# Memory norms' factors made beside other products, and feed-forward activations placed at another address

**Profile.** The page is one execution under the profiler, slowest core; times in us unless marked ns, Lnnn a source line. Parts: engine busy times, 40 slices in busy tenths (PEclk is TensorE's granted clock), DMA queues, the critical chain, the costliest instruction groups (busy, mean ns, idle before and its releaser), DMA issues.

```text
span 3224.1 us, 35390 instructions
## 1 busy us (share of the span) xinstructions
PE 3016.8 (94%) x14000; PEld 2446.1 (76%) x14000; DVE 1642.7 (51%) x2781; ACT 1251.2 (39%) x2072; POOL 128.2 (4%) x116
## 2 busy tenths in 40 slices
PE   7988998999989899989999898999999987999999
PEld 6766777788866778777888676778888865788887
DVE  6663555434456554554334576554434457554342
ACT  4565434323235554343222444434423323343141
POOL 1001000000010000000000100000000012000000
PEclk8998999999988999999999898999999987999999
DMA  3112311332221123113332122321232222123222
GB/s 124 39 33 86 108 56 53 105 98 92 97 68 39 37 73 112 59 52 99 98 97 93 65 95 77 104 79 47 91 102 94 98 98 85 40 86 101 95 96 81
DMA packets 78357, 261.99 MB, mean 81 GB/s; under 512 B 8944, under 2 KB 15472, under 8 KB 77552
## 3 DMA queue, kind: packets, MB, share of 16 engines
q1 hardware_dynamic: 77472, 258.25, 24.6%
q10 hardware_dynamic: 720, 1.48, 0.1%
HBM read 257.59 MB, written 2.10 MB: 81 GB/s over the span
## 4 chain that ended last, share of the span: by engine, by line
PE 79%; DVE 12%; ACT 5%; issue 2%; DMA 1%; POOL 0%; DVEq 0%; ACTq 0%; SPq 0%; POOLq 0%
PE bank L1038 21%; PE bank L1041 21%; PE bank L1039 21%; PE bank L1153 3%; PE bank L1169 3%; DVE w_lo L1510 2%; DVE xT L1549 2%; PE bank L1160 2%; PE bank L1033 2%; PE bank L1035 2%; PE bank L1034 2%; PE bank L1076 2%; DVE in_lo L1538 1%; PE bank L1062 1%; DVE wide L1546 1%
## 5 line engine op out<-in xcount | busy, mean ns | idle before, releaser
L1510 DVE TENSOR_TENSOR w_lo<-stage,w_hi 128x1024 fp32r<-128x1024 f32 (+3 forms) x480 | 579.5, 1214 | 976.6 <-ACT w_hi L1196 974.9
L1038 PE MATMUL bank<-in_hi,w_hi 128*128 128x512 f32 (+1 forms) x2400 | 945.9, 394 | 28.4 <-DVE w_lo L1510 11.0
L1041 PE MATMUL bank<-in_lo,w_hi 128*128 128x512 f32 (+1 forms) x2400 | 932.1, 388 | 20.5 <-DVE in_lo L1538 13.8
L1039 PE MATMUL bank<-in_hi,w_lo 128*128 128x512 f32 (+1 forms) x2400 | 929.0, 387 | 0.0
L1196 ACT ACTIVATE w_hi<-stage 128x1024 fp32r<-128x1024 f32 (+3 forms) x480 | 492.7, 1034 | 1008.3 <-PE bank L1041 940.9
L1038 PEld LDWEIGHTS bank<-in_hi,w_hi 128*128 128x128 f32 x2400 | 463.3, 193 | 127.7 <-issue 22.1
L1041 PEld LDWEIGHTS bank<-in_lo,w_hi 128*128 128x128 f32 x2400 | 461.1, 192 | 120.6 <-DVE in_lo L1538 23.3
L1039 PEld LDWEIGHTS bank<-in_hi,w_lo 128*128 128x128 f32 x2400 | 463.1, 193 | 92.2 <-issue 4.7
L1038 PE MATMUL bank<-h_hi,w_hi 128*128 128x512 f32 x864 | 340.8, 394 | 0.0
L1041 PE MATMUL bank<-h_lo,w_hi 128*128 128x512 f32 x864 | 339.8, 393 | 0.0
L1039 PE MATMUL bank<-h_hi,w_lo 128*128 128x512 f32 x864 | 337.7, 391 | 0.0
(11 more groups left out here) (261 smaller groups left out, 3095.8 us busy)
## 6 DMA issues: line engine op xcount, KB each, us to landing
stage<-weights_dram SPq DMA_DIRECT2D x446, 512.0 KB, 3.5
mem_stage<-memT_dram SPq DMA_DIRECT2D x48, 128.0 KB, 2.7
stage<-weights_dram SPq DMA_DIRECT2D x16, 256.0 KB, 2.5
stage<-weights_dram SPq DMA_DIRECT2D x10, 384.0 KB, 3.0
stage<-weights_dram SPq DMA_DIRECT2D x8, 416.0 KB, 3.1
xT<-xT_dram SPq DMA_DIRECT2D x4, 512.0 KB, 7.5
v_mem<-memT_dram SPq DMA_DIRECT2D x2, 1024.0 KB, 4.9
outT_dram<-xT SPq DMA_DIRECT2D x2, 1024.0 KB, 5.1
```

The lines of the kernel that those rows point to most:

```text
L1038: pe.engine.matmul(out, hi[:, j, cols], src_hi[:, p.src0 + c, 0:p.width], start=first, stop=False)
L1039: pe.engine.matmul(out, lo[:, j, cols], src_hi[:, p.src0 + c, 0:p.width], start=False, stop=False)
L1041: mm = pe.engine.matmul(out, hi[:, j, cols], src_lo[:, p.src0 + c, 0:p.width], start=False, stop=last)
L1510: dve.engine.tensor_tensor(t.w_lo[:, r, 0:n], t.stage[:, s, 0:n], t.w_hi[:, r, 0:n].bitcast(F32), ALU.subtract).then_inc(dve.up(sig.w_lo, ...
```

**Old kernel.**

- median of 3 runs: 3234.42 us (3230.95 to 3241.73)
- the profiled execution's own time: 3225.42 us
- its span: 3224.1 us
- mean granted clock of TensorE: 0.955
- PE busy: 3016.8 us (94%)
- DVE busy: 1642.7 us (51%)
- ACT busy: 1251.2 us (39%)
- POOL busy: 128.2 us (4%)
- chain that ended last: PE 79%, DVE 12%, ACT 5%, issue 2%, DMA 1%

**Reference program.**

```python
def rmsnorm(x, g):
    return x * rsqrt(mean(x * x, axis=-1) + EPS) * g

def first_block(x, mem, ...):
    for l in range(2):
        h = rmsnorm(x, g_mix_pre[l])
        # w_in gives q, k, v of three attentions: differential, MLA (by latents), sliding window
        o_a, o_b, o_c = diff_attention(...), mla_attention(...), swa_attention(...)
        x = x + rmsnorm(concat(o_a, o_b, o_c) @ w_out[l], g_mix_post[l])
        xo = cross_attention(rmsnorm(x, g_x_pre[l]), rmsnorm(mem, g_x_mem[l]), ...)
        x = x + rmsnorm(xo, g_x_post[l])
        gate, up = split(rmsnorm(x, g_ffn_pre[l]) @ w_ffn_in[l])
        x = x + rmsnorm((silu(gate) * up) @ w_ffn_out[l], g_ffn_post[l])     # 2816 inner features

def second_block(x, mem_2, ...):
    mem_n = rms_norm(mem_2, mem_norm_g)
    # per layer: a mixer, cross-attention to mem_n,
    x = x + square(relu(rms_norm(x) @ w1)) @ w2                              # 4096 inner features
```

**Modification.** Memory 0's factors are made beside the latent product of layer 0, with the roots and the spread in free steps of the window attention; memory 1's beside the first half of layer 0's feed-forward output product. The whole memory has a buffer of its own, so its load waits for nothing, and VectorE sums the squares instead of GpSimd. The latents' squares get an output buffer of their own. The MLA attention in layer 0 has 17 background steps instead of 37. Two unused buffers (`aside`, 352 and 368 words) in front of `h_hi` move the inner activations of the feed-forward parts so that their address leaves the same remainder by 2048 bytes as the split weights'. The scratch for dynamic DMAs is set to 4096.

```diff
-def mem_factors(s):
-    for i in range(2):
-        s.step("mem_whole", i)
-        yield
-        r = ("mem", i)
-        s.run(r, KD, MEM, ("mem_tok", i), ("mem_rows", i), ["pool"] * KD)
-        yield
-        for c in range(KD):
-            s.step("mem_square", r, i, c)
-            if c % 2:
-                yield
-        yield
-        s.roots(r, (6, 7))
-        yield
-        s.rows(r, (6, 7))
-        yield
+def mem_factors(s, i, banks=None):
+
+    r = ("mem", i)
+    s.run(r, KD, MEM, ("mem_tok", i), ("mem_rows", i), ["dve"] * KD)
+    for c in range(KD):
+        s.step("mem_square", r, i, c)
+        if c % 2:
+            yield
+    s.roots(r, banks)
+    yield
+    s.rows(r, banks)
+    yield
...
     s.phase()
+    if l == 0:
+        s.step("mem_whole", 0)
     s.step("lam", l)
...
     lat = Product(("lat", l), "w_in", l, KD, MIX_LATENT, norm, "in", "lat", blocks=TB, norm=norm)
-    s.run_product(lat)
-    s.background.append(latents(s, l))
+    beside = mem_factors(s, 0, (6, 7)) if l == 0 else iter(())
+    s.run_product(lat, None, beside)
+    s.background += [beside, latents(s, l)]
...
     steps = 17
-    if l == 0:
-        s.background.append(mem_factors(s))
-        steps += 20
     s.background.append(s.mem_job(("mem", 0, l, 0), 0, l, ("g_x_mem", KD * l), "halves", 1))
...
-        s.run_product(p)
+        beside = iter(())
+        if l == 0 and half == 0:
+            s.step("mem_whole", 1)
+            beside = mem_factors(s, 1)
+        s.run_product(p, None, beside)
...
-        self.mem_now = in_rows(self.v_mem, KD)
+        self.mem_now = sb(ctx, "mem_now", [P, KD, MEM])
...
+                    self.lat_squared = sb(heads, "lat_squared", [P, MLA_Q_RANK])
...
+                sb(space, "aside", [P, 352])
                 self.h_hi1 = sb(space, "h_hi", [P, most, S], F32R)
...
+            sb(space, "aside", [P, 368])
             self.h_hi2 = sb(space, "h_hi", [P, most, S], F32R)
...
-                act.engine.activation(t.squares[:, 1, 0:n], t.lat[:, m, a:a + n], ACT.Square,
+                act.engine.activation(t.lat_squared[:, 0:n], t.lat[:, m, a:a + n], ACT.Square,
...
+    def mem_square(r, i, c):
+        add_squares(r, c - 1)
...
-            dve.wait_ge(sig.rooted, ("rows", ("mem", 1)))
+            dve.wait_ge(sig.rooted, ("rows", ("mem", p.made)))
...
     def mem_whole(i):
-        sp.wait_before(*everyone)
         if i:
...
-    nc = bacc.Bacc("TRN2", target_bir_lowering=False, num_devices=1)
+    nc = bacc.Bacc("TRN2", target_bir_lowering=False, num_devices=1, dynamic_dma_scratch_size=4096)
```

More of the change, by code:

```diff
@@ L2095, in vector_program @@
                              gate_src=gate_src, head_square=head_square, head_roots=head_roots, head_spread=head_spread,
-                             turn=turn, plain=plain, mem_part=mem_part, lat_norm=lat_norm, lat_turn=lat_turn, lam=lam,
+                             turn=turn, plain=plain, mem_part=mem_part, mem_square=mem_square, lat_norm=lat_norm, lat_turn=lat_turn, lam=lam,
                              attend=attend, square_rows=square_rows, pos_split=pos_split, pos_dist=pos_dist, pos_near=pos_near,
@@ L2122, in chunk @@
         add_squares(n, c)
-    def mem_square(r, i, c):
-        add_squares(r, c)
     def leave_part(tile, part):
@@ L2150, in pool_sum @@
         pool.engine.tensor_copy(new[:, 0:width], now[:, 0:width]).then_inc(pool.up(sig.made_p, ("sum", c, width)), 1)
-    run_steps(schedule, dict(setup=setup, chunk=chunk, mem_square=mem_square, leave=leave_part, pos_near=pos_near,
+    run_steps(schedule, dict(setup=setup, chunk=chunk, leave=leave_part, pos_near=pos_near,
                              pool_sum=pool_sum, phase=pool.phase))
```

**After the run.** New time over old: 0.9912, so faster.

| | before | after |
|---|---|---|
| median | 3238.07 us (3230.95 to 3243.04) | 3207.61 us (3206.00 to 3211.55) |
| ratio | | 0.9912, 95% interval 0.9893 to 0.9931 |
| profiled execution, span | 3224.1 us, clock 0.955 | 3210.2 us, clock 0.953 |

The kernel is faster by 0.88%, 28.5 us of 3238 by the ratio (the two medians are 30.5 us apart). The two profiled executions differ by 13.9 us only: that of before was shorter than all four of its timed runs, that of after the longest of its four. The spans of the profiles are therefore no measure of the change; stages at the same clock are.

What follows compares the result with a forecast made beforehand. Layer 0's MLA attention was taken as bound by a chain over three engines (score matmul, maximum, exponential, transpose), with the norms spliced in. The terms -24 + 6 + 2 - 8 = -24 us gave 3210 us, range 3196 to 3223 us.

Steps and rivals of the forecast that it cites:

- the attention gives back 24 us: Layer 0's MLA attention: taking the memory norms out of its chain gives back about 24 of 24.9 us.
- the control: Layer 1's MLA attention, without norms: 74.3 us from first score matmul to first output transpose, against 99.2 us in layer 0.
- memory 0's norm costs 6 us in its new place: Squares beside the latent product, roots and spread in the window attention, two ScalarE table loads: estimated 6 us together.
- memory 1's norm costs 2 us beside the feed-forward product: Beside the first feed-forward output product, where TensorE never waits, only the sums' matmuls show: some 2 us.
- 10.5 us if the address is the cause of the slower triples, counted as 8: Feed-forward output products: 352 triples of matmuls gain 0.020 us and 512 gain 0.007 us; 8 of 10.5 us counted.
- one fast place and two slow ones: Triples of product matmuls: 0.680 us with in_hi, 0.700 us with block 1's h_hi, 0.687 us with block 2's.
- The way to the other side: Roots delay the latents by 16 us, layer 0's MLA attention gains only 15 us, addresses give nothing: 3235 us.
- the caution on the address: Counting 8 of the address's 10.5 us, as no row shows what sets the difference between triples.

**Why the prediction was right.**

Two changes in one kernel paid, and they add up. With the move of the norms alone it took 0.9951 of the time before, 16 us less; with the new address alone 0.9968, 10 us less; together 0.9912, 28.5 us less, where 26 would be the sum; the difference is within the intervals. The greater part, and the main cause, is that the norms left layer 0's MLA attention, which fell from 99.3 to 77.4 us.

- Forecast: the attention gives back 24 us, with layer 1's attention (74.3 us) as the control. Measured: 21.9 us in the profile of the changed kernel, 25.6 us (99.3 to 73.7 us) in that of the kernel with the move alone. The two differ by the clock, 0.96 and 1.00, at equal work; three more kernels without the norms there took 73.6 to 73.8 us, a fourth 75.4 us. The control was the right one: with the norms gone, layer 0 does what layer 1 does. Of the 25.6 us, 12.2 are less busy time of TensorE (82.3 to 70.1 us) and 13.4 less idle time. Only 14 matmuls fewer are in the stage, so most of the busy time went by the clock, which rose from 0.88 to 1.00 (a score matmul's record was 0.592 us at the median and up to 1.061 us in the kernel before, where the window from 252.70 to 254.70 us has a clock of 0.50, and at most 0.667 us in the kernel with the move alone). It was 0.86 and 0.88 in the two profiles with the norms in this stage and 0.96 to 1.00 in the six without: with the norms in the chain the stage had both more idle time and matmuls at the lower clock. The forecast named squares, sums and roots as what stood in the chain and left out the memory's load, which was exposed for 4.9 us.
- Forecast: memory 0's norm costs 6 us in its new place. Measured: 8.9 us from the first latent matmul to the first MLA score, 89.9 to 98.8 us. The kernel with the address alone, whose work in this stage is that of before, took 95.5 us at a clock of 0.85, so 5.6 us of difference occur here without any norm, and one pair of profiles can't size the term. Over all profiles the stage averages 98.3 us with the norm in the change's order and 91.3 us without, in either layer: about 7 us, and the clock was 0.86 to 0.88 with it, 0.89 to 0.94 without it in nine cases of ten. The forecast had no term for the clock in this stage. One mechanism in it is seen: the memory's and the latents' square roots stand 7 us apart with exponentials between, which makes two round trips of 1.28 us table loads instead of one. With the latents put first the stage took 95.2 us in one profile and the kernel gained nothing measurable, so the roots' place ahead of the latents is no large part.
- Forecast: memory 1's norm costs 2 us beside the feed-forward product. Measured: 1.0 us (60.2 against 59.2 us for the same product without it). TensorE had no wait there for anything (busy 61.0 of 61.0 us); the squares, sums and roots on the other engines were free.
- Forecast: 10.5 us if the address is the cause of the slower triples, counted as 8. Measured: a triple went from 0.700 to 0.680 us 352 times and from 0.687 to 0.680 us 512 times, 7.0 + 3.6 = 10.6 us by the rounded distances (the forecast has 10.5 for this sum), 10.0 us by the lengths of the eight products, and 10 us in the time of the kernel with the address alone. This was the term with the least ground: it rested on one fast place and two slow ones. It was right in size, which was partly luck, since nothing measured by then showed that the address made the difference. And "the remainder against the weights by 2048", as the change has it, is stricter than need be: 256, 512 and 1024 bytes off are as fast as 0, 0.680 us a triple.
- The way to the other side (the latents and all behind them 16 us later, a low clock kept in the MLA attention, an address that gives nothing) failed in all three parts: 7 to 9 us, a clock of 0.96 to 1.00, and 10 us.

The sum was -24 us and the measured change -28.5 us (by the interval, 22 to 35 us). The predicted 3210 us stood against 3207.61 us. With the measured terms the sum is -25.6 + 7 + 1 - 10 = -27.6 us. The forecast fell short mostly by the caution on the address, 2 us, on memory 1, 1 us, and by 1.6 us in the attention, against 1 us too little for memory 0. That the time itself came within 2.4 us is partly luck: the kernel before was measured at 3238.07 us beside the changed one, 3.65 us above the 3234.42 us that the forecast started from, and this made up for more than half of the gain that it missed.

**What to carry to other kernels.**

Before moving work, look for the same stage without it: a second layer said 24 us for taking it out of its old place, and 22 to 26 us were measured. What it costs in its new place takes several profiles to see, here about 7 us with 6 us between profiles of equal work. Put work for ScalarE and VectorE beside a product in which TensorE never waits, not into an attention whose engines hand one tile round: the same kind of norm cost 1 us beside the product and 22 to 26 us, for two of them, in the attention. When two groups of matmuls of one shape run at different distances, compare the addresses of their operands: here activations whose offset to the weights was a multiple of 256 bytes were fastest, and 128 bytes off cost 3% (0.680 against 0.700 us for a triple).

**What the runs showed of the hardware.**

The distance of matmuls (128x128 weights, 512 columns, fp32r, each with its own weight load, clock 1.00) went with the place of the activations in a partition: 0.227, 0.229 and 0.233 us (triples of 0.680, 0.687 and 0.700 us) at offsets to the weights of 0, 64 and 128 modulo 256 bytes. The weights kept one remainder by 2048, 128 bytes, and only the activations' changed, so the runs don't tell whether the offset to the weights or the address itself counts, and 192 wasn't tried. The weight loads' own duration stayed at 188 ns in all of them. A matmul's record is longer than the distance of starts: 394 ns at the median against 0.233 us for line 1038 with `h_hi` in block 1 of the kernel before.

The mean clock that TensorE is granted differs from one execution of a kernel to the next, and the time goes with it: of 20 runs of the kernel before on one chip, the shortest took 3225.08 us at a mean clock of 0.957 and the longest 3251.05 us at 0.946. The profiled execution of the kernel with the address alone was longer (3231.2 us at a mean clock of 0.950) than that of the kernel before (3224.1 us at 0.955), though over all runs it is 10 us faster (ratio 0.9968). The clock was 0.50 from 252.70 to 254.70 us and 1.00 in layer 1's MLA attention of the kernel before; if all time off 1.00 was at 0.50, an estimate, these means are 2 x 0.050 x 3231 = 323 us at the lower one against 2 x 0.045 x 3224 = 290 us. The profiled runs of these two kernels alone would have given the wrong sign. What did agree in all eight profiles was the distance of matmuls at a given offset, and the length of a stage at a clock of 1.00: layer 1's MLA attention took 74.2 or 74.3 us in each.
